# Paired jobs in two attentions, and an earlier start of the second layer's norm and values

## The diff under test

Three things are moved. The context attention's jobs start two together every third step instead of one each step, through `ab_jobs`; transposes and copies share a step, and the stream has one step more. The latent attention takes the maximum of a job one job ahead, and its values by pairs of heads, with the two heads' products alternating between the halves of a bank's partitions, and one copy and one subtraction for both. At the end of the first layer's pairs, the norm of block 0 is placed eight pairs earlier and six of the eight value units of block 0 stand before the last pairs' sums, one each, where two stood before the last sum. In the first block's second attention and in the context attention, the loops over heads and key blocks are exchanged.

```diff
@@ -95,11 +95,18 @@
...
 AB_AT, AB_JOBS = 13, 8
-AB_OUT = AB_AT + AB_JOBS + 7
+AB_OUT = AB_AT + 16
 AB_STEPS = AB_OUT + 8 + 1
 BEFORE_AB = 5 + UPS + TAIL
-STEPS = ([1] * BEFORE_AB + [1.5] * 4 + [3] * 7 + [1.5] * 5 + [1] * 21, [1] * (5 + 2 * (UPS + TAIL) + 5))
+STEPS = ([1] * BEFORE_AB + [1.5] * 4 + [3] * 7 + [1.5] * 5 + [1] * 22, [1] * (5 + 2 * (UPS + TAIL) + 5))
 EARLY = (1.0, 0.9)
+LEAD, V_EARLY = (4, 2), 6
+
+
+def ab_jobs(j, stage):
+
+    i, r = divmod(j - AB_AT - stage, 3)
+    return range(2 * i, 2 * i + 2) if r == 0 and 0 <= 2 * i < AB_JOBS else ()
 
@@ -562,9 +569,9 @@
...
             else:
-                for m in range(2):
-                    h = 2 * (n % 4) + m
-                    for kb in range(b + 1):
+                for kb in range(b + 1):
+                    for m in range(2):
+                        h = 2 * (n % 4) + m
                         last = pe.matmul(bank[4 + J % 2][m * HD:(m + 1) * HD, 0:P], v_tok[:, kb, 512 + h * HD:512 + (h + 1) * HD],
@@ -709,24 +716,21 @@
...
                     last.then_inc(unit_done, 1)
-                n = j - AB_AT - 4
-                if 0 <= n < AB_JOBS:
+                for n in ab_jobs(j, 4):
                     if n == 0:
...
                     att_weights_pe(pe, JOBS_CTX + n, 4, 6)
-                n = j - AB_AT - 6
-                if 0 <= n < AB_JOBS:
+                for n in ab_jobs(j, 5):
                     J = JOBS_CTX + n
...
                     pe.wait_ge(a_out, J - 1)
-                    for m in range(2):
-                        hh = 2 * (n % 4) + m
-                        for kb in range(2):
+                    for kb in range(2):
+                        for m in range(2):
+                            hh = 2 * (n % 4) + m
                             last = pe.matmul(bank[4 + J % 2][m * HD:(m + 1) * HD, 0:P], ctxV[:, kb, hh * HD:(hh + 1) * HD],
...
                     last.then_inc(a_pv, 1)
-                n = j - AB_AT
-                if 0 <= n < AB_JOBS:
+                for n in ab_jobs(j, 0):
                     J, b, hp = JOBS_CTX + n, n // 4, n % 4
@@ -784,7 +788,7 @@
...
                     pe_normed(pe, 0, 0)
-                pe_v(pe, L, 0, range(2 if L else 0, KD))
+                pe_v(pe, L, 0, range(V_EARLY if L else 0, KD))
                 pe_transposes(pe, z, 1)
@@ -879,16 +883,17 @@
...
                         next(steps, None)
-                    if p == PAIRS - 4:
+                    if p == PAIRS - 4 * LEAD[L] + 4:
                         pe_transposes(pe, z + 2, 0)
-                    if p < PAIRS - 2:
-                        pe_sum(pe, L, [p])
+                    unit = p - (PAIRS - 2 - V_EARLY)
+                    if L + 1 < DEPTH and 0 <= unit < V_EARLY:
+                        if unit == 0:
+                            pe_normed(pe, z + 2, 0)
+                            pe.wait_ge(c_res, 16)
+                        pe_v(pe, L + 1, 0, [unit])
+                    pe_sum(pe, L, [p])
                 for _ in steps:
                     raise AssertionError("steps of the context stream are left over")
-                if L + 1 < DEPTH:
-                    pe_normed(pe, z + 2, 0)
-                    pe_v(pe, L + 1, 0, range(2))
-                pe_sum(pe, L, range(PAIRS - 2, PAIRS))
             pe_transposes(pe, 2 * DEPTH, 1)
@@ -1060,19 +1065,17 @@
...
                         act.activation(ctxV[:, b, :], bank[6 + b][:, :], ACT.Copy).then_inc(ab_v, 1)
-                n = j - AB_AT - 7
-                if 0 <= n < AB_JOBS:
+                for n in ab_jobs(j, 6):
                     J = JOBS_CTX + n
...
                                    ).then_inc(a_out, 1)
-                n = j - AB_AT - 2
-                if 0 <= n < AB_JOBS:
+                for n in ab_jobs(j, 2):
                     if n == 0:
...
                     att_exp(act, JOBS_CTX + n, 2, S, False, 2)
-                if 0 <= j - AB_AT - 5 < AB_JOBS:
-                    att_copy(act, JOBS_CTX + j - AB_AT - 5, 4, 6)
+                for n in ab_jobs(j, 4):
+                    att_copy(act, JOBS_CTX + n, 4, 6)
                 yield
@@ -1218,15 +1221,16 @@
...
                             act_high(act, 2 * (Q - QUADS + 3) + s)
-                    if Q == QUADS - 1:
+                    if Q == QUADS - LEAD[L] + 1:
                         act_norm_evac(act, z + 2, next_gain(L), [0], 2)
...
                             next(steps, None)
-                    if Q == QUADS - 2:
+                    if Q == QUADS - LEAD[L]:
                         act_norm_squares(act, z + 2, [0])
                         act.activation(stat[:, 0, 12:13], half[:, 2:3], ACT.Gelu)
+                    if Q == QUADS - 2:
                         if L + 1 < DEPTH:
@@ -1520,10 +1524,10 @@
...
             for j in range(AB_STEPS):
-                if 0 <= j - AB_AT - 1 < AB_JOBS:
-                    att_plain_max(dve, JOBS_CTX + j - AB_AT - 1, 2, S, 2)
-                if 0 <= j - AB_AT - 3 < AB_JOBS:
-                    att_weights(dve, JOBS_CTX + j - AB_AT - 3, 2, S)
+                for n in ab_jobs(j, 1):
+                    att_plain_max(dve, JOBS_CTX + n, 2, S, 2)
+                for n in ab_jobs(j, 3):
+                    att_weights(dve, JOBS_CTX + n, 2, S)
                 if 0 <= j - AB_OUT - 1 < KD:
@@ -1951,15 +1955,19 @@
...
 
-        def pe_lat_values(pe, J, hh):
-            pe.wait_ge(a_cp, J + 1)
-            pe.wait_ge(a_out, J - 1)
-            half_ = slice(hh % 2 * HD, (hh % 2 + 1) * HD)
+        def pe_lat_values(pe, i):
+
+
+            J, hh = JOBS_AB + 2 * i, 2 * i % 8
+            pe.wait_ge(a_cp, J + 2)
+            pe.wait_ge(a_out, J - 2)
             for kb in range(4):
                 vals = lab_v if kb < NB else ctxV
-                last = pe.matmul(bank[4 + J % 2][half_, 0:P], vals[:, kb % NB, hh * HD:(hh + 1) * HD],
-                                 pt[:, J % 2, kb * P:(kb + 1) * P], start=(kb == 0), stop=(kb == 3))
-            last.then_inc(a_pv, 1)
+                for m in range(2):
+                    last = pe.matmul(bank[4 + i % 2][m * HD:(m + 1) * HD, 0:P], vals[:, kb % NB, (hh + m) * HD:(hh + m + 1) * HD],
+                                     pt[:, m, kb * P:(kb + 1) * P], start=(kb == 0), stop=(kb == 3))
+                    if kb == 3:
+                        last.then_inc(a_pv, 1)
 
@@ -1973,20 +1981,20 @@
...
             for n in range(16 + 2):
-                if n < 16:
-                    J, b, hh = JOBS_AB + n, n // 8, n % 8
-                    if n >= 2:
-                        pe.wait_ge(a_ex, J - 1)
+                for ahead in (range(2) if n == 0 else range(n + 1, min(n + 2, 16))):
+                    J, b, hh = JOBS_AB + ahead, ahead // 8, ahead % 8
+                    if ahead >= 2:
+                        pe.wait_ge(a_mt, J - 1)
                     for m, keys in enumerate((lab_k, ctxK)):
...
                     last.then_inc(a_lg, 1)
+                if n >= 3 and n % 2:
+                    pe_lat_values(pe, (n - 3) // 2)
                 if 1 <= n <= 16:
...
                     att_weights_pe(pe, JOBS_AB + n - 1, 4, 6)
-                if n >= 2:
-                    pe_lat_values(pe, JOBS_AB + n - 2, (n - 2) % 8)
             pe.wait_ge(a_ex, JOBS_AB + 16)
@@ -2033,11 +2041,11 @@
...
                     att_copy(act, JOBS_AB + n - 1, 4, 6)
-                if n >= 2:
-                    J, hh, toks = JOBS_AB + n - 2, (n - 2) % 8, slice((n - 2) // 8 * P, ((n - 2) // 8 + 1) * P)
-                    half_ = slice(hh % 2 * HD, (hh % 2 + 1) * HD)
-                    act.wait_ge(a_pv, J + 1)
-                    act.activation(hr1[half_, hh // 2, toks], bank[4 + J % 2][half_, 0:P], ACT.Copy).then_inc(a_or, 1)
+                if n >= 3 and n % 2:
+                    i = (n - 3) // 2
+                    toks = slice(i // 4 * P, (i // 4 + 1) * P)
+                    act.wait_ge(a_pv, JOBS_AB + 2 * i + 2)
+                    act.activation(hr1[:, i % 4, toks], bank[4 + i % 2][:, 0:P], ACT.Copy).then_inc(a_or, 1)
             for g in range(6):
@@ -2062,15 +2070,16 @@
...
             for n in range(18):
+                for ahead in (range(2) if n == 0 else range(n + 1, min(n + 2, 16))):
+                    att_biased_max(dve, JOBS_AB + ahead, 1, 2 * S, na_bias[:, ahead, :])
                 if n < 16:
-                    att_biased_max(dve, JOBS_AB + n, 1, 2 * S, na_bias[:, n, :])
                     att_weights(dve, JOBS_AB + n, 1, 2 * S)
-                if n >= 2:
-                    J, hh, toks = JOBS_AB + n - 2, (n - 2) % 8, slice((n - 2) // 8 * P, ((n - 2) // 8 + 1) * P)
-                    half_ = slice(hh % 2 * HD, (hh % 2 + 1) * HD)
-                    dve.wait_ge(a_or, n - 1)
-                    dve.tensor_tensor(hl1[half_, hh // 2, toks], bank[4 + J % 2][half_, 0:P], hr1[half_, hh // 2, toks],
-                                      ALU.subtract).then_inc(a_out, 1)
+                if n >= 3 and n % 2:
+                    i = (n - 3) // 2
```

(6 more changed lines are left out.)

## The program it belongs to

```python
def peer_ffn(h, w_query, sub_keys, expert_u, expert_v):
    ...
        act = jax.nn.gelu(jnp.einsum('td,ted->te', tb, expert_u[eb]).astype(jnp.float32), approximate=False)
        return jnp.einsum('te,ted->td', (gb * act).astype(tb.dtype), expert_v[eb])
...
def dense_attention(q, k, v):
    s = jnp.einsum('bqhd,bkhd->bhqk', q, k, preferred_element_type=jnp.float32) * (q.shape[-1] ** -0.5)
    p = jax.nn.softmax(s, axis=-1).astype(v.dtype)
    return jnp.einsum('bhqk,bkhd->bqhd', p, v)
...
def fourier_na_mixer(h_lat, h_ctx, w_in, rpb, w_out, need_ctx_out):
    ...
    b_l = neighbourhood_attention(q_l, k_l, v_l, k_c, v_c, rpb)
    ...
    b_c = dense_attention(q_c, k_c, v_c).reshape(h_ctx.shape[0], h_ctx.shape[1], NA_DIM)
```

## Where the time went without the edit

| | us |
|---|---|
| median of 3 timed runs (lowest, highest) | 3199.03 (3198.68, 3199.69) |
| the profiled execution, its span | 3195.85, 3194.1 |
| TensorE busy, VectorE busy, ScalarE busy | 2940.9, 2342.8, 1262.1 |
| first layer, last pair's dot product on VectorE | 1065.28 |
| second layer, transposes of token block 1 start on TensorE | 1080.93 |
| latent attention, logits of job 3, of job 15 start | 2415.48, 2447.11 |
| latent attention, ScalarE waits for VectorE's maximum (2412 to 2462) | 16.5 |
| latent attention, VectorE waits for ScalarE's exp (2412 to 2462) | 13.2 |
| ScalarE's load of another function table (Exp to Gelu or back) | 1.28 each |

### One profiled run, no edit

The page is one execution under the profiler, slowest core; times in us unless marked ns, Lnnn a source line. Parts: engine busy times, 40 slices in busy tenths (PEclk is TensorE's granted clock), DMA queues, the critical chain, the costliest instruction groups (busy, mean ns, idle before and its releaser), DMA issues. The chain is left out here.

```text
span 3194.1 us, 43359 instructions
## 1 busy us (share of the span) xinstructions
PE 2940.9 (92%) x15676; PEld 2371.2 (74%) x15676; DVE 2342.8 (73%) x4680; ACT 1262.1 (40%) x2941; POOL 702.9 (22%) x701
## 2 busy tenths in 40 slices
PE   8999899996777899989999899959999999999998
PEld 5877577673445487657766587729997999997998
DVE  5777777778876786687777977787855887866664
ACT  2423423223354342342222322255555544445543
POOL 1103333334433111233333333330000010000000
PEclk9999999998988999999999999979999999999999
DMA  9659999999998878899999999986761787852453
GB/s 361 222 201 387 400 417 418 419 418 414 402 378 333 318 253 307 329 414 415 417 418 418 413 417 418 417 357 208 245 233 52 245 279 248 272 189 68 165 180 105
DMA packets 202772, 1003.51 MB, mean 314 GB/s; under 512 B 23760, under 2 KB 24560, under 8 KB 136768
## 3 DMA queue, kind: packets, MB, share of 16 engines
q0 software_dynamic: 99968, 635.81, 49.8%
q1 hardware_dynamic: 100944, 361.15, 31.7%
q10 hardware_dynamic: 1648, 3.78, 0.3%
HBM read 999.57 MB, written 1.05 MB: 313 GB/s over the span
## 5 line engine op out<-in xcount | busy, mean ns | idle before, releaser
L340 PE MATMUL bank<-hT,ring 128*128 128x256 f32 x3744 | 842.9, 382 | 0.0
L340 PEld LDWEIGHTS bank<-hT,ring 128*128 128x128 f32 x3744 | 716.3, 192 | 156.2 <-issue 63.0
L1437 DVE CUSTOM_DVE_ANT_0 gring<-gring,t_tok 128x1024 f32<-128x1024 f32 x402 | 490.4, 1222 | 273.7 <-DMA gring<-in_expert_uv,idx 265.1
L467 POOL DMA_INDIRECT gring<-in_expert_uv,idx x402 | 472.4, 1175 | 900.2 <-PE bank L637 543.9
L637 PE MATMUL bank<-gring,dg 128*128 128x512 f32 x792 | 411.8, 649 | 117.1 <-ACT dg L964 117.0
L1782 DVE TENSOR_TENSOR wl<-ring,wr 128x1024 fp32r<-128x1024 f32 x309 | 377.3, 1223 | 170.2 <-ACT wr L1777 170.1
L954 ACT ACTIVATE gel<-pre 128x1 f32<-128x1 f32 x512 | 103.4, 202 | 906.5 <-DVE pre L1437 899.1
L1777 ACT ACTIVATE wr<-ring 128x1024 fp32r<-128x1024 f32 x309 | 324.9, 1057 | 328.4 <-PE bank L1788 305.8
L1786 PE MATMUL bank<-hr,wr 128*128 128x258 f32 (+1 forms) x1512 | 428.4, 283 | 0.2 <-DVE wl L1782 0.2
L1788 PE MATMUL bank<-hr,wl 128*128 128x258 f32 (+1 forms) x1512 | 428.2, 283 | 0.0
L1787 PE MATMUL bank<-hl,wr 128*128 128x258 f32 (+1 forms) x1512 | 426.4, 282 | 0.0
(11 more groups left out here) (345 smaller groups left out, 4250.8 us busy)
## 6 DMA issues: line engine op xcount, KB each, us to landing
ring<-in_stream SPq DMA_DIRECT2D x679, 512.0 KB
lat_ada<-in_ada POOLq DMA_DIRECT2D x66, 512.0 KB, 5.3
t_tok<-in_ada POOLq DMA_DIRECT2D x56, 512.0 KB, 5.8
gring<-in_ada POOLq DMA_DIRECT2D x56, 512.0 KB, 6.4
gring<-in_expert_uv,idx POOLq DMA_INDIRECT x402
na_bias_sb<-in_na_bias POOLq DMA_DIRECT2D x1, 4096.0 KB, 14.2
x<-in_x SPq DMA_DIRECT2D x2, 512.0 KB, 4.3
gs<-in_cond ACTq DMA_DIRECT2D x2, 512.0 KB, 7.2
```

The lines of the kernel that those rows point to most:

```text
L340: last = pe.matmul(out, w[:, k * P:(k + 1) * P], act_T[:, k, :], start=(k == 0), stop=(k == KD - 1))
L467: pool.indirect_dma_start(out=pair_at(L, place_), out_offset=None, in_=io[f"expert_uv{L}"], in_offset=bass.IndirectOffsetOnAxis(ap=idx[:, ...
L1437: dve.tensor_tensor_reduce(out=rows, in0=rows, in1=t_tok[:, p // SLOTS, :], scale=1.0, scalar=0.0, op0=ALU.mult, op1=ALU.add, accum_out=pr ...
```

## On the chip

The edit saved 0.71% of the run time.

| | us |
|---|---|
| before, median of 4 (lowest, highest) | 3199.2 (3198.68, 3199.69) |
| after, median of 4 (lowest, highest) | 3176.0 (3171.31, 3178.85) |
| ratio after / before, 95% interval | 0.9929, 0.9917 to 0.9940 |
| profiled executions: span before, after | 3194.1, 3174.3 |

The kernel became 0.71% faster: 3199.2 x (1 - 0.9929) = 22.7 us, with the interval 19 to 27 us. The two profiled spans differ by 19.8 us, and three places account for them.

The account below looks back on a forecast made before the run. The prediction took three stretches as bound by waiting, not by one full engine, with gathers bounding the layer. Gains of 10, 4 and 5 us summed to 19 us, 3199 to 3180 us, range 3168 to 3191.

Parts of the forecast that it names:

- the 10, 5 and 4 us: Forecast gains: context attention 10 us, latent attention 5 us, end of the first layer 4 us; sum 19 us.
- forecast at 10 us: Context attention: two jobs every third step separate the dependences and halve table changes; two thirds of 15 us return.
- one window of 40 us: Context attention: gathers ran at 261 GB/s against 415 right behind, missing bandwidth worth 15 us of transfers.
- forecast at 4 us: Layer's end: two value units remain, 3.5 us; block 1's norm ends the wait; last sum no longer behind two units.
- forecast at 5 us: Latent attention: two-head values and the maximum taken ahead, counted as 0.3 us a job for 16 jobs.
- a round trip of VectorE and ScalarE: Latent attention: the maximum taken ahead breaks it, while TensorE's transposes still wait on the weights.
- the forecast 0.4: Latent attention: value products of two heads together save about 0.4 us a job.
- The way to slower, 3206 us: Layer's end: six early value units and late context steps hold back the last sums; costs 7 us; slower had chance 0.04.

## Afterwards

### Why the prediction was right

**The cause.** The main gain is the context attention's: with that part of the change alone the kernel took 3186.2 us instead of 3198.5 (10.9 us by the ratio), and the gathers, which bound this layer, ran at 378 GB/s instead of 338 over the 140 us that hold the attention. The latent attention's stretch is 5.3 us shorter. The new end of the layer alone gave 3.5 us (0.6 to 6.4). The sum, 19.7 us, lies within the measured 19 to 27, and each part came out near the 10, 5 and 4 us that were forecast.

**The context attention, forecast at 10 us, measured at 10.9 (12.7 us in transfers).** The mechanism was right: TensorE's logits waited 12.1 us for ScalarE's exp and that exp 12.7 us for TensorE's transposes, because they stood in the same step, and while TensorE stood there it did not make the sums that free the gathers' slots. Both waits are gone after the change, and the gathers' own wait for TensorE's sums fell from 39.1 to 26.5 us (925 to 1000 us). The size was argued from one window of 40 us, of which two thirds were to come back; 8 of its 15 us came back (40 x 85 / 415), and the other 4.5 of the 12.7 came from the 100 us before it, which the sum had left out. That the total came so near is in part luck. The reasons are not all weighed: with the dependent stages put back into one step the kernel lost 5.7 us, with the halved table loads undone 2.2 us, with both 7.0 us. Each of these times, like that of the whole change, has an interval of some 4 us either way, so only the 7.0 stands clear of noise: about half of the gain goes with the two together, their shares are not shown, and the context stream, which grew by one to three steps in these runs, may have a part in the loss. What the other half comes from is not settled.

The Trainium skill (ScalarE: Activation LUTs, What ACT_TABLE_LOAD costs) gives about 1283 ns for a load and 1380 ns of drain, 2.66 us for each change of set. The trace agrees with the load, 1.28 us; no row shows a drain beside it, the next row starting within some 0.02 us.

**The end of the layer, forecast at 4 us.** It was right that the last sum would come free and that the wait would go over from value units to block 1's norm: from the last sum to the transposes of block 1 it took 6.8 us instead of 10.1. From the last pair's dot product to those transposes it took 9.0 us instead of 15.7. What the forecast missed is that TensorE then has nothing to do. It idled 3.27 us, its granted clock read 0.55, and the transposes and values behind it took 0.9 and 2.1 us longer. So of the 6.6 us gained at the transposes 3.7 were left at the next projection: 27.7 us from the last dot product, against 31.3. The six profiles with the new end took 27.1 to 28.6 us there, the two with the old end 31.3 each, which agrees with the 3.5 us of this part alone. The forecast's 4 us came near without the clock in it. In the profiles of the whole change and of the context attention alone the next projection starts at the same time, 1083.16, but the last dot product stood at 1055.51 in the first and at 1051.85 in the second; whether the value units held it back or the executions differ is not shown. The norm itself was late because ScalarE's Silu for the next conditions, with its two table loads 4.6 us, stood in front of its squares, which started 2.0 us after their input was ready.

**The latent attention, forecast at 5 us, measured at 5.3.** The size held, the account behind it only in part. The forecast called this stretch, like the others, bound by waiting, and counted on the maximum taken ahead to break a round trip of VectorE and ScalarE. TensorE was the full engine: busy 34.2 of the 35 us from 2412 to 2447. A round of two jobs took 5.27 us, of which the value products took 2.04. With two heads in the two halves of the partitions, sixteen entries took the 1.03 us that eight of one head had taken, 0.5 us a job and not the forecast 0.4; the round shrank to 4.73, so about half of the 1.01 us saved on TensorE came back, within a wait of 0.73 us for VectorE's weights. Without the maximum ahead the waits of the round trip were back, 16.2 and 14.3 us, but the round took 4.87, so the values are most of it. The Trainium skill (TensorEngine Tiling (Array Packing), Tiling Modes) describes two column tiles of 64 that load and multiply independently of each other. The trace agrees, 16 entries in the time of 8. It also shows that the two heads need not alternate: in the first block's second attention, where only that order was changed, the 48 entries took 4.4 us in both profiles.

**The way to slower, 3206 us, did not come.** The first early value unit waited 1.32 us for the context stream's last residual, and three of the sums behind the early units waited for their diagonal matrices, 2.22 us at most; TensorE idled before these three, so the units did not hold them. The 7 us that this way would have cost were an assumption, worked out from no row.

### What to carry to other kernels

When streams are interleaved step by step on engines that execute in order, look in the waits for pairs that name each other (A waits for B, B waits for A): a dependence may stand in the same step at both ends, and in the context attention starting the jobs in pairs and further apart brought back much of what the stall took from a third party, the gathers. Such a pair costs only where an engine that others wait for stands still in it: in the latent attention one of 16.5 and 13.2 us was worth 0.13 us a round. Work that is moved out of a wait should be priced with what the engine does in the time that it leaves: a TensorE that now idles came back at a lower clock here, and that gave back 2.9 of the 6.6 us. Before products are made by halves of the partitions, see whether TensorE is the full engine of that stretch; here another engine's wait took back about half of what they saved.

### What the runs showed of the hardware

The granted clock is not the same in each execution of the same code. In the latent attention of before, from 2407 to 2433 us, it read 1.00, and TensorE was busy 22.6 of these 26 us; with only the context attention changed, the same instructions in the window that answers to it read (windows, columns as above):

```profile
2394.00:2420.00 26.00, 23.23 (x122) 17.32 (x123) 13.93 (x41) 14.24 (x34) 0.00 (x0) 0.87 0.11 36
```

and the stretch from the first logits to the transform took 47.9 us instead of 45.5. A difference of 2 us between two single profiles of this kernel can thus be the clock's alone. From the projection behind the first layer's end to the latent attention, where the kernels are the same but for the order of a few products, the eight profiles took 1307.8 to 1313.7 us, and the times of the kernel before spread from 3194.2 to 3202.4 us in 15 runs.
